# A hybrid DeltaNet / Hyena layer on one core: the front of the kernel rewritten

## The edit

The output is meant to be the same; what moves is in the front and in the first head pass.

- **Gates.** The gate weights are no longer split. They are loaded raw behind t15 (before: behind t10), ScalarE packs 32 of 128 columns, and TensorE multiplies them in plain f32 with the unsplit `h` in four groups of 32 array columns, four k-tiles at a time. ScalarE copies the four partial sums out, and one matmul with a selector adds them (`gates_sum`).
- **Spectra.** The taps are sorted into even and odd ones. Only half of the frequencies are transformed, by 8 matmuls in place of 16; VectorE makes sum and difference (`kri_pair`) of the even bank and of the odd one, which ScalarE copies out. The transform's table in the front is half as large (256 KB).
- **Order.** k and v parts stand ahead of t31, all of v's first half in the chunk of t24 to t27.
- **Columns.** `rows_to_columns` is four transposes, and VectorE adds the four groups by a reduction before the bias.
- **Late row and loads.** `late_row` moves from ahead of `tok` to the end of the first pass; `pr(4)` takes its place there. GpSimd's four late tiles wait for the gate parts that read the same memory.

```diff
+            part, n, b = q // 2, q % 2, 2 * q + t
+            if b >= 3 and t == 0:
+                pe.wait_ge(odd_out, (b - 3) // 2 + 1)
+            elif b >= 3:
+                pe.wait_ge(kri_made, (b - 3) // 2 + 1)
+            pe.matmul(G[3 + b % 3][:, :], dft_f[:, part, t], ab[:, part, t, n * 512:(n + 1) * 512],
+                      start=True, stop=True).then_inc(fl_pe, 1)
...
-            pr(0); pr(1); pr(2); pr(3); late_row(); scan("z0"); inv("tok"); scan("s0"); uh(); pr(4); scan("k1"); pr(5); inv("dec")
+            pr(0); pr(1); pr(2); pr(3)
+            if p is Hf:
+                pr(4)
+            scan("z0"); inv("tok"); scan("s0"); uh()
+            if p is not Hf:
+                pr(4)
+            scan("k1"); pr(5); inv("dec")
...
-            pr(31); scan("tr"); mod(); inv("UT6")
+            pr(31); scan("tr"); late_row(); mod(); inv("UT6")
...
-                    last = pe.matmul(G[1][:, b * 2:(b + 1) * 2], rows[:, b * P:(b + 1) * P], sel[:], start=True, stop=True)
+                    last = pe.transpose(G[1][:, b * P:(b + 1) * P], rows[:, b * P:(b + 1) * P], IDN)
...
+            def gates_part(i):
+                if i == 0:
+                    pe.wait_ge(gw_packed, 1)
+                pe.wait_ge(h_hi, 4 * i + 4)
+                for g in range(4):
+                    last = pe.matmul(G[2][32 * g:32 * g + 32, :], gw[:, 4 * i + g].rearrange("p a r -> p (a r)"), xc[:, 4 * i + g],
+                                     start=(i == 0), stop=(i == 3))
+                last.then_inc(gparts, 1)
+            def gates_sum():
+                pe.wait_ge(gparts_out, 1)
+                pe.matmul(G[2][0:64, :], gsel[:].rearrange("p a q r -> p (a q r)"), rr[:, 2], start=True, stop=True).then_inc(gsum, 1)
...
-            chunk(4, lambda: spectra(13, 15), lambda: spectra(15, 16), lambda: gates_part(0, 2), lambda: gates_part(2, 4))
-            chunk(5, lambda: k_part(0, 2), lambda: k_part(2, 4), lambda: gates_part(4, 6), lambda: gates_part(6, 8))
-            chunk(6, lambda: k_part(4, 6), lambda: k_part(6, 8), lambda: gates_part(8, 10), lambda: gates_part(10, 12))
-            chunk(7, lambda: k_part(8, 10), lambda: k_part(10, 12), lambda: v_part(0, 2))
+            chunk(2, lambda: spectra(0, 1), lambda: spectra(1, 2), lambda: spectra(2, 3), lambda: spectra(3, 4))
+            chunk(3, lambda: None, lambda: spectra(4, 5), lambda: spectra(5, 6), lambda: spectra(6, 7))
+            chunk(4, lambda: spectra(7, 8), lambda: None, lambda: gates_part(0), lambda: k_part(0, 2))
+            chunk(5, lambda: k_part(2, 4), lambda: gates_part(1), lambda: k_part(4, 6), lambda: k_part(6, 8))
+            chunk(6, lambda: v_part(0, 2), lambda: v_part(2, 4), lambda: v_part(4, 6), lambda: v_part(6, 8))
+            chunk(7, lambda: gates_part(2), lambda: k_part(8, 10), lambda: k_part(10, 12))
             rows_to_columns(7)
-            v_part(2, 8)
-            gates_part(12, KT_N).then_inc(w_used, 1)
+            v_part(8, 12)
+            gates_part(3)
             k_part(12, KT_N)
-            v_part(8, KT_N)
+            gates_sum()
+            v_part(12, KT_N)
...
-            tile_done(act, GA, 0, 0)
+            act.wait_ge(gparts, 4)
+            act.copy(rr[:, 2], G[2][:, :]).then_inc(gparts_out, 1)
+            act.wait_ge(gsum, 1)
             act.wait_ge(gates_dve, 1)
...
+                v.tensor_reduce(modc[:, :, c0:c0 + 4], G[1][:, :].rearrange("p (b g r) -> p r b g", b=4, g=4)[:, 0:2],
+                                mybir.AxisListType.X, addv).then_inc(mod_cols, 1)
+                v.drain()
+                v.tensor_tensor(modc[:, :, c0:c0 + 4], modc[:, :, c0:c0 + 4],
+                                bmod[:, c0:c0 + 4].unsqueeze(1).broadcast_to([P, 2, 4]), addv)
...
+            kri_pair(v, 0)
             x_normed(0, 4)
             h_scales(0)
+            kri_pair(v, 1)
             x_normed(4, 8)
-            split_lo(v, GA, 0, 0)
             mod_columns(2)
             h_rest(0)
+            kri_pair(v, 2)
             x_normed(8, KT_N).then_inc(xn_done, 1)
+            kri_pair(v, 3)
             mod_columns(3)
             h_scales(1)
             split_lo(v, H0, 0, 0)
```

More of the change, by code:

```diff
@@ L137, in host_constants @@
     C, S = np.cos(t * w), np.sin(t * w)
+    by_parity = np.concatenate([np.arange(0, SEQ, 2), np.arange(1, SEQ, 2)])
+    c["c_dft_front"] = np.stack([C, S])[:, by_parity, :P].reshape(2, 2, P, P).transpose(2, 0, 1, 3).astype(f).copy()
+    mirrored = np.concatenate([np.arange(P), np.arange(SEQ - 1, P - 1, -1)])
+    C, S = C[:, mirrored], S[:, mirrored]
     tile = lambda a: a.astype(f).reshape(2, P, SEQ).transpose(1, 0, 2)
@@ L391, in tile_number @@
         def tile_number(p, i, j):
-            return st.tile(p, i, j) - 1
+            return st.tile(p, i, j)
         PAIR_USES, HEAD_PIECES = (11, 11, 10), 16 * (HEADS - 1)
@@ L693, in filter_dft_pe @@
         def filter_dft_pe(pe, q, t):
[L695 to L704, removed]
+            part, n, b = q // 2, q % 2, 2 * q + t
+            if b == 0:
+                pe.wait_ge(fl_dve, 12)
+            if b >= 3 and t == 0:
[4 more added lines that the diff above has]
+                      start=True, stop=True).then_inc(fl_pe, 1)
         def hyena_forward(pe, q):
@@ L788, in late_row @@
                     for b in range(4):
-                        last = pe.matmul(F[1][:, b * 2:(b + 1) * 2], rows[:, b * P:(b + 1) * P], sel[:], start=True, stop=True)
+                        last = pe.matmul(F[0][:, b * 2:(b + 1) * 2], rows[:, b * P:(b + 1) * P], sel[:], start=True, stop=True)
                     last.then_inc(rows_t, 1)
-            pr(0); pr(1); pr(2); pr(3); late_row(); scan("z0"); inv("tok"); scan("s0"); uh(); pr(4); scan("k1"); pr(5); inv("dec")
+            pr(0); pr(1); pr(2); pr(3)
[5 more added lines that the diff above has]
+            scan("k1"); pr(5); inv("dec")
             scan("z1"); pr(6); scan("s1"); inv("dT"); pr(7); pr(8); scan("k2"); inv("kT"); inv("qT"); pr(9); inv("kk")
@@ L867, in rows_to_columns @@
                 for b in range(4):
-                    last = pe.matmul(G[1][:, b * 2:(b + 1) * 2], rows[:, b * P:(b + 1) * P], sel[:], start=True, stop=True)
+                    last = pe.transpose(G[1][:, b * P:(b + 1) * P], rows[:, b * P:(b + 1) * P], IDN)
                 last.then_inc(rows_t, 1)
[L871 to L877, removed]
+            def gates_part(i):
[3 more added lines that the diff above has]
+                for g in range(4):
+                    last = pe.matmul(G[2][32 * g:32 * g + 32, :], gw[:, 4 * i + g].rearrange("p a r -> p (a r)"), xc[:, 4 * i + g], start=(i == 0), stop=(i == 3))
+                last.then_inc(gparts, 1)
+            def gates_sum():
+                pe.wait_ge(gparts_out, 1)
+                pe.matmul(G[2][0:64, :], gsel[:].rearrange("p a q r -> p (a q r)"), rr[:, 2], start=True, stop=True).then_inc(gsum, 1)
             def squares(j):
@@ L1138, in filter_sin, with odd_evac @@
             act.activation(fm[0:FW, 0], fm[0:FW, 1], ACT.Sin).then_inc(fl_act, 1)
[L1140 to L1144, removed]
+        def odd_evac(act, q):
+            act.wait_ge(fl_pe, 13 + 2 * q)
+            if q >= 2:
+                act.wait_ge(kri_made, q - 1)
+            act.copy(odd[:, q % 2], G[3 + (2 * q + 1) % 3][:, :]).then_inc(odd_out, 1)
         @block.scalar
@@ L1197, in _ @@
             rows_evac(1)
-            filter_evac(act, 0)
-            filter_evac(act, 1)
+            odd_evac(act, 0)
+            odd_evac(act, 1)
             rows_evac(2)
-            split_hi(act, GA, 0, 0)
-            filter_evac(act, 2)
             h_part(0)
-            filter_evac(act, 3)
-            filter_evac(act, 4)
+            odd_evac(act, 2)
             rows_evac(3)
-            filter_evac(act, 5)
+            odd_evac(act, 3)
             act.wait_ge(mod_used, 16)
+            act.wait_ge(gw_in, 16)
+            act.copy(gw[:], gw_raw[:, :, 0:2, 0:16]).then_inc(gw_packed, 1)
             split_hi(act, H0, 0, 0)
-            filter_evac(act, 6)
-            filter_evac(act, 7)
             h_part(1)
@@ L1717, in filter_sums_dve, with kri_pair @@
             last.then_inc(fl_dve, 1)
+        def kri_pair(v, q):
+            part, n = q // 2, q % 2
+            even, o = G[3 + 2 * q % 3][:, :].rearrange("p (c n) -> p c n", c=2), odd[:, q % 2].rearrange("p (c n) -> p c n", c=2)
+            v.wait_ge(odd_out, q + 1)
+            v.tensor_tensor(kri_f[part][:, 0, 2 * n:2 * n + 2], even, o, addv)
+            a, b = (even, o) if part == 0 else (o, even)
+            v.tensor_tensor(kri_f[part][:, 1, 2 * n:2 * n + 2], a, b, subv).then_inc(kri_made, 1)
         @block.vector
@@ L1938, in head_dve @@
                 inv("D5"); sm(1); inv("M6"); pc(14, 15); inv("DT6"); pc(15, 16); cv(4); re(4); inv("D6"); sm(2); scan("mix")
-                cv(5); mod(); zm(); inv("Z")
+                cv(5); late_row(); mod(); zm(); inv("Z")
                 v.drain()
@@ L2279, in _ @@
```

(2 more changed lines are left out.)

50 lines of the change are left out of this document (28 added, 22 removed).

## The program it belongs to

```python
m = silu(cvec) @ w_mod + b_mod                      # six vectors of 2048 for x, and for ctx
h = rmsnorm(s, norm_pre_mix) * (1 + sc_a) + sh_a    # x and ctx, 512 tokens together
proj = h @ w_in                                     # k, v, q, beta/decay (32 columns), z, hyena
beta = sigmoid(ba[..., 0]); g = -exp(a_log) * softplus(ba[..., 1] + dt_bias)
# 8 heads of a gated DeltaNet, both directions, from k, v, q, beta, g
taps = concat([hf, zeros(1, C), hb[:0:-1]]); K = rfft(taps, n=2 * L)   # 256 + 255 taps, 1024 channels
y = x0 * (irfft(rfft(uh, 2 * L) * K)[:L] + hyena_bias * uh)
out = concat([o, y]) @ w_out                        # then norms, a SwiGLU FFN of width 5632
```

## The kernel as it stood

| | us |
|---|---|
| median of three runs | 1659.94 |
| lowest, highest | 1659.55, 1661.95 |
| span of the profiled execution (first to last instruction) | 1656.4 |

### One profiled run, no edit

The page is one execution under the profiler, slowest core; times in us unless marked ns, Lnnn a source line. Parts: engine busy times, 40 slices in busy tenths (PEclk is TensorE's granted clock), DMA queues, the critical chain, the costliest instruction groups (busy, mean ns, idle before and its releaser), DMA issues.

```text
span 1656.4 us, 26896 instructions
## 1 busy us (share of the span) xinstructions
PE 1610.9 (97%) x10074; PEld 1405.0 (85%) x10074; DVE 1148.9 (69%) x1699; ACT 770.3 (47%) x1285; POOL 117.3 (7%) x214
## 2 busy tenths in 40 slices
PE   6998999999999999999998999999999999999997
PEld 2356999999998998999997888888888888888886
DVE  4827889899898997777777555555555555655665
ACT  3436465564646556433346444444444444343331
POOL 1001010110101110000110000000000000111110
PEclk9998999999999999999999999999999999999998
DMA  9996344353544435234992454454445447877872
GB/s 368 419 361 231 122 169 153 130 189 116 167 141 144 162 126 185 102 103 166 340 342 119 153 202 172 183 203 190 170 197 203 176 178 246 281 249 251 283 248 91
DMA packets 83067, 332.59 MB, mean 201 GB/s; under 512 B 8073, under 2 KB 24538, under 8 KB 56668
## 3 DMA queue, kind: packets, MB, share of 16 engines
q1 hardware_dynamic: 63168, 262.44, 43.1%
q0 software_dynamic: 19408, 67.77, 12.3%
q10 hardware_dynamic: 396, 1.10, 0.3%
HBM read 327.09 MB, written 4.19 MB: 200 GB/s over the span
## 4 chain that ended last, share of the span: by engine, by line
PE 83%; DMA 7%; DVE 5%; ACT 2%; DVEq 1%; issue 1%; ACTq 0%; SPq 0%
PE o L502 21%; PE g L509 10%; PE o L509 9%; PE g L514 5%; PE o L514 5%; DMA w_mod_tile_o<-in_w_mod_t 4%; DMA w_mod_raw<-in_w_mod_t 3%; PE g L594 2%; PE g L525 2%; PE o L525 2%; PE g L526 2%; PE o L527 2%; PE o L526 2%; PE g L527 2%; PE g L605 2%; DVE w_mod_sum_o L1534 1%
## 5 line engine op out<-in xcount | busy, mean ns | idle before, releaser
L464 DVE TENSOR_TENSOR w_lo<-w_raw,w_hi 128x2048 fp32r<-128x2048 f32 x202 | 462.5, 2290 | 201.7 <-ACT w_hi L459 201.3
L459 ACT CAST w_hi<-w_raw 128x2048 fp32r<-128x2048 f32 x203 | 388.6, 1914 | 217.7 <-PE o L527 73.9
L509 PE MATMUL o<-h_hi_lo,w_hi 128*128 128x512 f32 x688 | 166.9, 391 | 2.0 <-DVE h_hi_lo L2068 2.0
L509 PE MATMUL g<-h_hi_lo,w_hi 128*128 128x512 f32 x704 | 167.9, 391 | 0.0
L502 PE MATMUL o<-h_lo,w_hi 128*128 128x256 f32 (+1 forms) x864 | 152.1, 318 | 0.0
L509 PEld LDWEIGHTS g<-h_hi_lo,w_hi 128*128 128x128 f32 x704 | 129.4, 188 | 25.1
L502 PE MATMUL o<-h_hi,w_hi 128*128 128x256 f32 (+1 forms) x864 | 149.3, 318 | 1.2 <-ACT hy_x L1264 1.2
L509 PEld LDWEIGHTS o<-h_hi_lo,w_hi 128*128 128x128 f32 x688 | 126.5, 188 | 27.3 <-DVE h_hi_lo L2068 1.5
L502 PE MATMUL o<-h_hi,w_lo 128*128 128x256 f32 (+1 forms) x864 | 147.9, 315 | 0.0
L502 PEld LDWEIGHTS o<-h_hi,w_hi 128*128 128x128 f32 x864 | 121.0, 190 | 9.2 <-ACT hy_x L1264 1.4
L502 PEld LDWEIGHTS o<-h_lo,w_hi 128*128 128x128 f32 x864 | 121.8, 192 | 7.9 <-issue 0.8
(11 more groups left out here) (405 smaller groups left out, 2710.7 us busy)
## 6 DMA issues: line engine op xcount, KB each, us to landing
w_raw<-in_w_ff_t SPq DMA_DIRECT2D x88, 1024.0 KB, 5.8
w_raw<-in_w_heads_t SPq DMA_DIRECT2D x56, 1024.0 KB, 4.9
w_mod_raw<-in_w_mod_t SPq DMA_DIRECT2D x32, 1024.0 KB, 11.2
w_raw<-in_w_down_t SPq DMA_DIRECT2D x32, 1024.0 KB, 6.9
w_mod_piece_h<-in_w_mod_t POOLq DMA_DIRECT2D x112, 256.0 KB, 3.6
w_raw<-in_w_out_t SPq DMA_DIRECT2D x16, 1024.0 KB, 8.3
w_mod_tile_o<-in_w_mod_t POOLq DMA_DIRECT2D x16, 1024.0 KB, 9.7
w_mod_piece_d<-in_w_mod_t POOLq DMA_DIRECT2D x64, 256.0 KB, 6.0
```

Of the source, the lines that this page charges most:

```text
L459: e.copy(whi[p.split[j]][:], raw[p.raw[j]][:]).then_inc(hi_ready, 1)
L464: e.tensor_tensor(wlo[p.split[j]][:], raw[p.raw[j]][:], whi[p.split[j]][:].bitcast(F32), ALU.subtract).then_inc(lo_ready, 1)
L509: return e.matmul(o[:, :], a, xs.rearrange("p q n -> p (q n)"), start=first, stop=False)
```

## Forecast, written ahead of the run

TensorE's stream was taken to bound the kernel, except the ScalarE and VectorE chain ahead of the first pass. 3.75 (5.1 less 1.35) plus 1.05 gave +4.8; 2.6 of half clock made +7.4, 1667.3 us, range 1661.0 to 1671.5.

## On the chip

The edit hardly moved the run time (+0.40%).

| | before | after |
|---|---|---|
| median of 7 runs each, us | 1660.01 | 1665.24 |
| lowest, highest | 1657.22, 1662.4 | 1663.87, 1670.54 |
| span of the profiled execution | 1656.4 | 1663.3 |

The ratio after to before is 1.0040, with a 95% interval of 1.0028 to 1.0051: the kernel is slower, by 6.6 us as a ratio and 5.2 between the medians. The predicted 1667.3 lay 2.1 us above the median, inside its range.

A forecast was written before the change was run, and what follows sets the result against it.

The forecast's parts named there:

- `kt`'s slack: Ahead of the first pass: VectorE has 1.35 us in hand over TensorE at `kt`, taken off the 5.1 delay.
- Transfers: Tile loads in the front: a transform table smaller by 256 KB lands all 0.6 us sooner.
- Spectra: Spectra and normalising in the front: VectorE has 3.2 us more; between 0 and 2.5 could come through, taken as 0.
- Stall at v: Behind t24's transposes: TensorE waits for VectorE's remainder of v until 96.55; t31 ends at 114.6, net +2.6.
- Half clock behind it: After the 4.5 us pause before v: half clock from 95.0 to 101.8, 2.6 us lost; 4.3 by the longer one.
- Rival C: Stall at v costs nothing as t27 to t31 come late anyhow: +1.6, 1661.5; chance 0.15.
- t31 to S: From t31 to ScalarE's gate work (S): gate part, k part and sum take 4.9 behind `h` for 2.3; S 5.1 later.
- S to `q_silu`: From the start of ScalarE's gate work to q's SiLU: chain not changed, 30.7 us.
- Late row: Moved to the first pass's end, it costs TensorE 1.05 us on the path, at full clock.
- A: Rival: the same stall before v, but the clock stays up; +4.8, 1664.7; chance 0.27.
- B: The forecast itself: stall before v and half clock after it; +7.4, 1667.3, or 1669.0 with the longer half clock; chance 0.50.
- D: Rival: the first pass starts at full clock, 3.75 us and `late_row`'s excess come back; -4.6, 1655.4; chance 0.08.

The follow-up runs named there:

- e4: Kernel after with four unread 128x512 matmuls ahead of the first v part; 1664.77 us, ratio 1.0029 to the kernel before.
- e5: Kernel after with two unread 128x512 matmuls in the q phase's wait alone; 1664.82 us, ratio 1.0031 to the kernel before.
- e8: e6 with three unread matmuls in the wait for t24 and two in the q phase; 1655.49 us, ratio 0.9977 to the kernel before.
- e3: Kernel after with the late row again ahead of `tok`, `pr(4)` left in advance; 1664.46 us, ratio 1.0028 to the kernel before.
- e7: Kernel before with only the late row moved to the first pass's end and `pr(4)` in advance; 1659.5 us, ratio 1.0008.
- e10: Kernel after, same order, with unread matmuls at v, ahead of `gates_part(3)` and in the q phase; 1663.49 us, ratio 1.0021 to the kernel before.
- e9: e8 with four more unread matmuls ahead of the late row; 1656.51 us, ratio 0.9987 to the kernel before.
- e1: Kernel after with two k parts moved ahead of v and a v part kept for the wait on `h`; 1660.81 us, ratio 1.0007 to the kernel before.
- e6: Kernel after with e1's fill, `gates_sum` behind one k step of the last k part, late row ahead of `tok`; 1658.3 us, ratio 1.0000 to the kernel before.
- e2: Kernel after with `gates_sum` ahead of the last k part; 1666.44 us, ratio 1.0041 to the kernel before.

## Afterwards

### Why the prediction was right, step by step

The mechanism was right: a stall at v, half clock behind it, a row of work behind `h`, `kt`'s slack, the late row on the path. The sum, +7.4, came out at +6.97 in the trace; two terms that it did not have, of opposite sign, nearly cancel, so that it came this close is in part luck. Term by term, predicted and measured: end of t31 +5.2 and +4.3; from there to the gates' activation +2.45 and +1.4; from the activation to `q_silu` 0 and +1.2; `kt`'s slack -1.35 and -1.2; the late row +1.05 and +1.3.

- **Transfers.** -0.6 was predicted; t24 starts 1.16 sooner (91.05 to 89.89). SyncE issues the loads of `xc` 0.30 sooner already (4.56 for 4.86); where the rest comes from was not traced.
- **Spectra.** Costed at 0, with 2.5 as the bound. TensorE does stand there, 3.31 us at 51.14 for the first pair, and half clock follows (53.1 to 59.9); it waits again, 3.15 us until 72.43 for a tile, with half clock from 73.6 to 77.0. Since t24 still waits for its tile (1.49 us), none of it comes through. The 0 holds.
- **Stall at v.** Predicted from 92.05 to 96.55; it ran from 91.54 to 96.12, ended by v's remainder. e4 gives t31 without the half clock: 114.41 for the 114.6 of the sum.
- **Half clock behind it.** Predicted from 95.0 to 101.8, 2.6 us; it was 94.03 to 100.86, and by e4 it costs 1.9 (2.1 counted from t24, which starts at 90.16 there). Together t31 is 4.3 later, against 5.2. Rival C (t31 by 111.5) falls.
- **t31 to S.** This is the term that was mis-sized. The row behind `h_hi` took 5.1 (122.80 to 127.90), 4.9 by the sum; but S was taken to begin with the table load, 1.28, and that is now hidden in the wait for the sum. From `h_hi` to the first activation it grew by 1.5, not by 2.6. The Trainium skill, page "ScalarE: Activation LUTs", section "What ACT_TABLE_LOAD costs", gives 1283 ns for the load alone, and the trace agrees at 1.28; that it can run ahead of its activation's wait is what these rows add.
- **S to `q_silu`.** "Not changed" was wrong by 1.2: from the activation it is 30.6, against 29.4 before (151.61 less 120.91 and the load's 1.28), and e5 and e8 show 29.1 without the second half clock. The prediction gave only the 4.5 us pause a fall of the clock in its sum, and named the 2.4 us pause ahead of `gates_part(3)` as one that its range leaves out; the pause that did it was in the q phase, which it did not look at.
- **`kt`'s slack.** 1.35 predicted; `q_silu` is 6.92 later and `kT` 5.71, so 1.2 of the delay was taken up.
- **Late row.** 1.05 predicted at the end of the pass; by e3 1.3, by e7 0.9. Ahead of `tok` it is free in e3, where half clock lasts until 164.6 and `kT` still starts as `kt` ends. In the kernel before it was not: without it, in e7, `kT` is 1.3 sooner, the 1.35 of slack. But e7 also has 6.8 us of half clock there in place of 10.2, so the row's own share of the 1.3 is not measured apart.
- **A or B.** The clock fell, so it was B. e10 comes near A's price: +3.5 by the ratio [1.7, 5.1], with 3.5 us of half clock still in it, where the sum had +4.8, and 3.5 once the hidden load is taken off. The rows that the chances went by were not all: the trace of the kernel before also has a wait of 2.15 us, until 879.90, with half clock behind it (last section).
- **D.** Its price, 3.75 for a pass that starts at full clock, was wrong in itself: it leaves out that `kt` is VectorE's, ready at 163.99 in the kernel before, so that TensorE could have won 1.35 at most. The kernel after starts its first pass at full clock (1.00 from 158.5 to 171.0) and `kT` waits for `kt` all the same; e9 gives the full clock and wins nothing.

What the experiments settle: the loss is the order in TensorE's queue (e1 takes back 5.5 of 6.6 by the ratios, e6 all of it). How much of it is half clock that the stalls bring is known roughly: e10 takes back 3.1 of 6.6 by the ratios, and 3.1 of 7.0 at the second `tok`, but its interval and that of the kernel after overlap. The other parts of the change are together no loss: put in another order (e6) they are level with the kernel before. They were not run one by one, and e8, which is ahead, has unread matmuls besides; the kernel before was not run with such matmuls in its own waits. What stays open is which half clocks an ordinary execution has. The same wait is followed by half clock in one profile and not in another, and a kernel has one profile; that this makes the spread of the times, 6.5 us in e2, is likely but not shown.

### What to carry to other kernels

Before work is moved ahead in an engine's queue, look up who makes its operand and what stands ahead of that on the maker's own queue: v's remainder stood behind columns that TensorE had only just made, and TensorE then stood with seven tiles queued behind it. The maker's idle time is not all free for it either: look up when its own operand comes. Price a stall together with the clock behind it, and look at every wait of a few microseconds in the stretch, the far ones too; real work that is moved into such a wait (e6) costs nothing, while with unread matmuls in one wait alone half clock lay behind a later one (e4, e5) and the time could not be told from that of the kernel after. And before a gain is booked for an engine, ask which other engine's result its next step needs (e9).

### What the runs showed of the hardware

The same wait can end either way. Behind the wait for `h`, 2.44 to 2.46 us in five kernels, the clock stayed at 1.00 in the kernel after and in e5, and went to half in e2, e3 and e4, for 3.4 us; behind the q phase's 2.58 us it was half for 10.2 us in the kernel after and in e4, for 6.8 in e1, and for 3.4 in e3 (2.59 there). The prediction took 2.94 us as a length that leaves the clock alone; in e1 a wait of 2.94 ahead of `tok`, from 151.0, was followed by 3.4 us of half clock. In the kernel before itself a wait of only 2.15 us ended at 879.90, and after 3.1 us of work the clock was at half:

```profile
883.00:886.40 3.40, 3.40 (x18) 3.40 (x18) 3.25 (x9) 0.00 (x0) 0.00 (x0) 0.52 0.00 0
```

So a single row of a wait that left the clock alone bounds nothing. The Trainium skill, page "TensorE: Matmul & The Clock Gate", section "HAM oscillation — how this bites in real kernels", tells of bursts that each start slow after a wait; these rows agree for some waits and not for others of the same length.

Small and unexplained: at the end of the kernel TensorE waits 5.0 us for `rms_diagonal` in place of 4.63, in the kernel after and in all that were made from it.
